# Two layers with PEER experts: tile 2's last 32 value rows move into the second matrix build

### What is the reference?

```python
def peer_ffn(h, w_query, sub_keys, u_tab, v_tab):
    # 8 heads, product keys 2 x 128, top-16 of 256 candidates: 128 experts of 16384 for each token
    xb = h.reshape(-1, PEER_BLOCK, d)          # tiles of 128 tokens
    def block(xt):
        q = (xt @ w_query).reshape(t, PEER_HEADS, 2, PEER_HALF)
        s = jnp.einsum('thpk,pek->thpe', q, sub_keys).astype(jnp.float32)
        ...
        top_s, pos = lax.top_k(cand_s, PEER_TOPK)
        idx = jnp.take_along_axis(cand_i, pos, axis=-1)
        g = jax.nn.softmax(top_s, axis=-1).astype(xt.dtype)
        act = jax.nn.gelu(jnp.einsum('thkd,td->thk', u_tab[idx], xt), approximate=False)
        return jnp.einsum('thk,thkd->td', g * act, v_tab[idx])
```

### What was edited?

Of tile 2's 128 value rows the last 32 (heads 6 and 7) are no longer gathered and added in items 20 to 24 but in slots 2 of item 24 to 1 of item 25, two in a slot, beside the second build (`LATE_AT`, their gathers one slot earlier in `FETCH_AT`). For this stretch they have four buffers, one of which was a u buffer, and the u rows have two in place of three; their diagonals alternate in two places of the `keys` memory, and gates of tile 2 lie in `bmod`'s memory. The build starts at slot 2 of item 24, not 4. ScalarE makes the B one-hots of every second group and VectorE those of the others (before: three of four, and one of four), and VectorE's one-hots stand in front of the dot of their slot. Picks for items 26 and 27 move from items 22 and 23 to item 25, so that items 14 and 18 have one pick each, not two.

```diff
--- before.py
+++ after.py
@@ -47,8 +47,8 @@
 N1 = len(ORDER)
 ORDER = ORDER + [(3, h) for h in range(PH)]
 ITEM = {th: n for n, th in enumerate(ORDER)}
-PICKS = {n: [n + 2] for n in list(range(14)) + list(range(26, NITEM - 2))}
-PICKS.update({14: [16, 17], 15: [18], 16: [19], 17: [20], 18: [21, 22], 19: [23], 20: [24], 21: [25], 22: [26], 23: [27]})
+PICKS = {n: [n + 2] for n in list(range(24)) + list(range(26, NITEM - 2))}
+PICKS[25] = [26, 27]
 N4 = 28
 
 TORD = [0, 2, 1, 3]
@@ -60,10 +60,17 @@
 CHUNK_NO = {tc: i for i, tc in enumerate(CHUNKS)}
 
 V_AT = {}
-for _i in range(PH):
+for _i in range(PH - 2):
     for _m in range(TOPK):
         _at = (ITEM[2, _i] + 1) * TOPK + 5 + 2 * _m
         V_AT[_at // TOPK, _at % TOPK] = _i * TOPK + _m
+Z_LATE = (PH - 2) * TOPK
+LATE_AT, FETCH_AT = {}, {at: [z] for at, z in V_AT.items()}
+for _j in range(2 * TOPK):
+    _at = N1 * TOPK + 2 + _j // 2
+    LATE_AT.setdefault((_at // TOPK, _at % TOPK), []).append(Z_LATE + _j)
+    _at = _at - 1 if _j >= 4 else (N1 * TOPK + 1 if _j == 3 else N1 * TOPK - 8 + _j)
+    FETCH_AT.setdefault((_at // TOPK, _at % TOPK), []).append(Z_LATE + _j)
 NGRP = P // 4
 W0_AT = {}
 for _g in range(NGRP):
@@ -71,9 +78,9 @@
     W0_AT[_at // TOPK, _at % TOPK] = _g
 W1_AT = {}
 for _g in range(NGRP):
-    _at = N1 * TOPK + 4 + _g // 2
+    _at = N1 * TOPK + 2 + _g // 2
     W1_AT.setdefault((_at // TOPK, _at % TOPK), []).append(_g)
-B1_ACT = [sum(i % 4 != 3 for i in range(g + 1)) for g in range(NGRP)]
+B1_ACT = [sum(i % 2 == 0 for i in range(g + 1)) for g in range(NGRP)]
 
 
 def slots():
@@ -82,6 +89,8 @@
     for s in range(NROW):
         if s < N1 * TOPK:
             c = s % 6
+        elif s < N1 * TOPK + 18:
+            c = s % 2
         elif s < N4 * TOPK:
             c = (s - N1 * TOPK) % 3
         else:
@@ -99,9 +108,12 @@
 
 def value_slots():
 
-    v_slot, v_nth, v_prev, used, last = [], [], [], [0] * 4, [None] * 4
+    v_slot, v_nth, v_prev, used, last = [], [], [], [0] * 5, [None] * 5
     for z in range(2 * HK):
-        c = z % 3 if z < HK + (N4 - 1 - N1) * TOPK else z % 4
+        if Z_LATE <= z < HK:
+            c = (0, 1, 2, 4)[z % 4]
+        else:
+            c = z % 3 if z < HK + (N4 - 1 - N1) * TOPK else z % 4
         v_slot.append(c)
         v_nth.append(used[c])
         v_prev.append(last[c])
@@ -111,6 +123,10 @@
 
 
 V_SLOT, V_NTH, V_PREV, V_USES = value_slots()
+U2_LAST = max(s for s in range(N1 * TOPK) if U_SLOT[s] == 2)
+U2_AGAIN = min(s for s in range(N1 * TOPK, NROW) if U_SLOT[s] == 2)
+V4_FIRST = min(z for z in range(HK) if V_SLOT[z] == 4)
+V4_LAST = max(z for z in range(HK) if V_SLOT[z] == 4)
 
 
 def dense_slots():
@@ -236,7 +252,7 @@
         row = [modb[:, AF, :], modb[:, SHF, :], r3[:, 3072:4096]]
         ab1 = [m.rearrange("p (s q n) -> p s q n", s=2, q=4) for m in row]
         u_row = [r3[:, 1024 * i:1024 * (i + 1)] for i in range(4)] + row[0:2] + [r1[:, 1024:2048]]
-        v_row = [modb[:, GM, :], r3[:, 4096:5120], r3[:, 5120:6144], r2[:, 0:1024]]
+        v_row = [modb[:, GM, :], r3[:, 4096:5120], r3[:, 5120:6144], r2[:, 0:1024], r3[:, 2048:3072]]
         d_row = row + [r1[:, 0:1024], r2[:, 1024:2048]]
         w_sp = [r2[:, :].rearrange("p (a t) -> p a t", a=NKEY), r1[:, :].rearrange("p (a t) -> p a t", a=NKEY)]
         fin_row = r5[:, 2048:3072]
@@ -250,6 +266,8 @@
         silu = sb("silu", [P, KD, 2])
         norms = sb("norms", [P, 2 * DEPTH, KD])
         bmod = sb("bmod", [P, DEPTH, MODB])
+        gates2 = bmod[:, :, :].rearrange("p a n -> p (a n)")[:, 0:4 * TOPK]
+        diag_late = keys[:, 0, :, :]
 
         modc = [sb(f"modc{L}", [P, MODB, 2 - L]) for L in range(DEPTH)]
         a_mix = [sb(f"a_mix{L}", [P, KD, 2 - L]) for L in range(DEPTH)]
@@ -328,7 +346,7 @@
         atT_ok = sem("atT_ok")
 
         u_in = [sem(f"u_in{i}") for i in range(7)]
-        v_in = [sem(f"v_in{i}") for i in range(4)]
+        v_in = [sem(f"v_in{i}") for i in range(5)]
         d_in = [sem(f"d_in{i}") for i in range(5)]
         u_free = sem("u_free")
         v_pe = sem("v_pe")
@@ -409,7 +427,10 @@
 
 
         def gg_pre(n):
-            return gg_mem[n >= N1][:, (n % 4) * TOPK:(n % 4 + 1) * TOPK]
+            return (gg_mem[1] if n >= N1 else gates2)[:, (n % 4) * TOPK:(n % 4 + 1) * TOPK]
+
+        def diag_of(z):
+            return diag[:, z % 4, :] if z < Z_LATE else diag_late[:, z % 2, :]
 
         def gg_top(n):
             return gg_mem[n >= N1][:, 64 + (n % 4) * TOPK:64 + (n % 4 + 1) * TOPK]
@@ -612,6 +633,8 @@
                         pool.wait_ge(idx_ok, NITEM * L + n + 1)
                     if s == 4:
                         pool.wait_ge(hn_ok, NT * L + NT)
+                    if s == U2_AGAIN:
+                        pool.wait_ge(v_pe, HK * L + V4_LAST + 1)
                     if s == N4 * TOPK:
                         pool.wait_ge(d_free, NKEY * L + 16)
                     if U_PREV[s] is not None:
@@ -622,6 +645,8 @@
                     zz = z if t == 2 else HK + z
                     if zz == 0:
                         pool.wait_ge(x_ok[L], NT)
+                    if zz == V4_FIRST:
+                        pool.wait_ge(u_free, NROW * L + U2_LAST + 1)
                     prev = V_PREV[zz]
                     if prev is not None and prev >= HK:
                         pool.wait_ge(v_dve, HK * L + prev - HK + 1)
@@ -635,8 +660,8 @@
                     for k in range(TOPK):
                         if n < NITEM:
                             u_row_of(n, k)
-                        if (n, k) in V_AT:
-                            v_row_of(2, V_AT[n, k])
+                        for z in FETCH_AT.get((n, k), []):
+                            v_row_of(2, z)
                         if n > N1 and k >= 4:
                             v_row_of(3, (n - N1 - 1) * TOPK + k - 4)
                     if n > N1:
@@ -960,7 +985,7 @@
                     c = V_SLOT[z]
                     pe.wait_ge(v_in[c], 16 * (V_USES[c] * L + V_NTH[z] + 1))
                     for half in range(2):
-                        ins = pe.matmul(ps[:, half, :], diag[:, z % 4, :], v_row[c][:, half * BIG:(half + 1) * BIG],
+                        ins = pe.matmul(ps[:, half, :], diag_of(z), v_row[c][:, half * BIG:(half + 1) * BIG],
                                         start=(z == 0), stop=(z == HK - 1), skip_group_check=True)
                     ins.then_inc(v_pe, 1)
 
@@ -1009,7 +1034,7 @@
                             ins = turn_gates(ab_f[1][:, a, :], a)
                         ins.then_inc(tr_ps, 1)
                     for k in range(TOPK):
-                        if n == N1 and k == 4:
+                        if n == N1 and k == 0:
                             pe.wait_ge(gd_w, 2 * L + 2)
                             turn_gates(gd_pre[1], 2).then_inc(tr_ps, 1)
                         if (n, k) in V_AT:
@@ -1024,6 +1049,8 @@
                             spread_0(W0_AT[n, k])
                         for g in W1_AT.get((n, k), []):
                             spread_1(g)
+                        for z in LATE_AT.get((n, k), []):
+                            add_row(z)
 
                 pe.wait_ge(tr_ok, 3 * L + 3)
                 pe.wait_ge(w0_ok, NGRP * L + NGRP)
@@ -1178,10 +1205,12 @@
 
                 def make_diag(z):
                     act.wait_ge(w_ok, 2 * PH * L + z // TOPK + 1)
-                    if z >= 4:
+                    if z >= Z_LATE + 2:
+                        act.wait_ge(v_pe, HK * L + z - 1)
+                    elif z >= 4:
                         act.wait_ge(v_pe, HK * L + z - 3)
                     gate = gg_pre(ITEM[2, z // TOPK])[:, z % TOPK:z % TOPK + 1]
-                    act.activation(diag[:, z % 4, :], ident[:], ACT.Copy, scale=gate).then_inc(dg_in, 1)
+                    act.activation(diag_of(z), ident[:], ACT.Copy, scale=gate).then_inc(dg_in, 1)
 
                 def exps(t):
                     act.wait_ge(gd_sub, 2 * L + t + 1)
@@ -1296,7 +1325,7 @@
                             if g == NGRP - 1:
                                 keep_0(g)
                         for g in W1_AT.get((n, k), []):
-                            if g % 4 != 3:
+                            if g % 2 == 0:
                                 one_hots_1(g)
                             if g == 0:
                                 take_gates(1, 2, 2, 3)
@@ -1304,6 +1333,8 @@
                                 keep_1(g - 1)
                             if g == NGRP - 1:
                                 keep_1(g)
+                        for z in LATE_AT.get((n, k), []):
+                            make_diag(z)
                     if n == 28:
                         done_square(0, 2)
                 for i, t in ((1, 0), (2, 1), (3, 3)):
@@ -1466,7 +1497,7 @@
                     t, h = ORDER[n]
                     ct = Count(dve, tk, KSTEPS * (NITEM * L + n))
                     score = [sc_mem[t][:, (2 * h + a) * P:(2 * h + a + 1) * P] for a in range(2)]
```

(12 more changed lines are left out.)

### Where does the old version spend its time?

One profiled execution on the slowest core, in us unless ns is written; L12 is line 12 of the kernel. 1 busy time (PEld: TensorE's weight loads), 2 busy tenths in 40 slices (PEclk: granted clock), 3 DMA queues, 4 the chain that ended last, 5 costly groups with the idle time before them and its releaser, 6 DMA issues.

```text
span 3510.7 us, 27047 instructions
## 1 busy us (share of the span) xinstructions
PE 2599.2 (74%) x7540; PEld 1311.2 (37%) x7540; DVE 2477.0 (71%) x5325; ACT 881.3 (25%) x2089; POOL 1857.3 (53%) x1659
## 2 busy tenths in 40 slices
PE   8999988465564556799998495765654466899993
PEld 3546773222222223544443342322222234444441
DVE  3563447878888877766666528778898887666757
ACT  2003341011125565600000211111156566200000
POOL 0001213778777786344544106777777773445454
PEclk9999999888878878799999797888877797899996
DMA  8662015999999998599999427999999995899997
GB/s 304 239 246 90 1 58 184 332 328 338 335 321 335 350 333 310 202 392 370 404 404 393 141 101 246 343 340 348 345 339 338 335 363 183 335 385 393 399 400 295
DMA packets 295942, 1044.13 MB, mean 297 GB/s; under 512 B 30336, under 2 KB 30720, under 8 KB 295424
## 3 DMA queue, kind: packets, MB, share of 16 engines
q0 software_dynamic: 231744, 847.35, 66.2%
q1 hardware_dynamic: 64064, 195.21, 14.5%
HBM read 1040.34 MB, written 2.10 MB: 297 GB/s over the span
## 4 chain that ended last, share of the span: by engine, by line
DMA 28%; PE 25%; POOL 24%; DVE 11%; issue 10%; ACT 2%; SPq 0%; DVEq 0%; ACTq 0%; POOLq 0%
POOL r L604 16%; DMA r<-peer_v,idx 15%; POOL modb L604 8%; DMA r<-peer_u,idx 7%; PE ps L963 4%; DMA modb<-peer_v,idx 3%; PE ps L814 3%; DVE r L1461 3%; PE ps L746 2%; PE ps L756 2%; DVE ps L1593 2%; PE ps L836 2%; PE ps L983 2%; DMA modb<-peer_u,idx 2%; PE ps L764 2%
## 5 line engine op out<-in xcount | busy, mean ns | idle before, releaser
L604 POOL DMA_INDIRECT r<-peer_u,idx x768 | 863.9, 1125 | 646.4 <-DVE r L1461 278.1
L1461 DVE CUSTOM_DVE_ANT_0 r<-r 128x1024 f32<-128x1024 f32 x768 | 928.1, 1224 | 324.6 <-DMA r<-peer_u,idx 320.2
L963 PE MATMUL ps<-r 128*128 128x512 f32 x680 | 412.5, 739 | 333.1 <-DMA r<-peer_v,idx 307.0
L604 POOL DMA_INDIRECT r<-peer_v,idx x354 | 416.5, 1176 | 307.5 <-DVE ps L1593 223.8
L1035 PE MATMUL ps<-r 128*128 128x512 f32 x1152 | 505.4, 594 | 8.5 <-DMA r<-peer_v 8.5
L1035 PE MATMUL ps<-modb,r 128*128 128x512 f32 x896 | 402.1, 601 | 9.4 <-DMA modb<-peer_v 9.1
L604 POOL DMA_INDIRECT modb<-peer_u,idx x256 | 318.0, 1242 | 135.8 <-issue 72.8
L1461 DVE CUSTOM_DVE_ANT_0 modb<-modb,r 128x1024 f32<-128x1024 f32 x256 | 308.6, 1225 | 77.4 <-DMA modb<-peer_u,idx 75.1
L963 PE MATMUL ps<-modb,r 128*128 128x512 f32 x344 | 204.4, 725 | 214.3 <-DMA modb<-peer_v,idx 196.9
L963 PEld LDWEIGHTS ps<-r 128*128 128x128 f32 x680 | 135.3, 220 | 547.6 <-issue 469.4
L1035 PEld LDWEIGHTS ps<-r 128*128 128x128 f32 x1152 | 219.1, 191 | 285.8 <-issue 272.7
(11 more groups left out here) (196 smaller groups left out, 3403.0 us busy)
## 6 DMA issues: line engine op xcount, KB each, us to landing
r<-peer_v SPq DMA_DIRECT2D x144, 512.0 KB, 6.8
modb<-peer_v SPq DMA_DIRECT2D x112, 512.0 KB, 6.8
r<-w_mod POOLq DMA_DIRECT2D x20, 2048.0 KB, 8.6
r<-w_query SPq DMA_DIRECT2D x8, 2048.0 KB, 12.1
r<-w_qkv SPq DMA_DIRECT2D x6, 2048.0 KB, 11.4
r<-peer_u,idx POOLq DMA_INDIRECT x768, 6.2
r<-w_mod SPq DMA_DIRECT2D x4, 2048.0 KB, 16.1
r<-bias_in SPq DMA_DIRECT2D x3, 2048.0 KB, 11.5
```

Source lines behind the costliest of these rows:

```text
L604: pool.indirect_dma_start(out=dst, out_offset=None, in_=table, in_offset=bass.IndirectOffsetOnAxis(ap=idx[:, t, col:col + 1], axis=0)).the ...
L963: ins = pe.matmul(ps[:, half, :], diag[:, z % 4, :], v_row[c][:, half * BIG:(half + 1) * BIG], start=(z == 0), stop=(z == HK - 1), skip_gr ...
L1461: dve.tensor_tensor_reduce(u_row[c], u_row[c], hx[t], 1.0, 0.0, ALU.mult, ALU.add, out).then_inc(u_free, 1)
```

### How long did it take before?

| | |
|---|---|
| time, median of 3 runs | 3499.12 us (3495.31 to 3508.49) |
| profiled execution | 3512.52 us, its span 3510.7 us |
| PE busy | 2599.2 us (74%) |
| DVE busy | 2477.0 us (71%) |
| ACT busy | 881.3 us (25%) |
| POOL busy | 1857.3 us (53%) |
| HBM read | 1040.34 MB, 297 GB/s over the span |
| last chain | DMA 28%, PE 25%, POOL 24%, DVE 11%, issue 10% |

### What was predicted before the run?

VectorE was to bound the gathers and TensorE the build: 29 us saved a layer, 28 lost in the build and some 3 at tile 3's start, +3 with shared buffers, 6 in all, giving 3505 us (3472 to 3543).

### What happened to the run time?

The edit saved 0.68% of the run time.

The changed kernel takes 3488.02 us (median), the kernel before 3509.77 us: the ratio is 0.9932, with a 95% interval of 0.9912 to 0.9952. Run again beside the kernel before it gave 0.9923 (0.9903 to 0.9943). So the change makes the kernel 0.7% faster, about 22 us, where 6 us slower than the 3499.12 us known then had been forecast.

A forecast was written before the change was run, and what follows sets the result against it.

The forecast's parts named there:

- Saving in items 20 to 23: Gathers before the second build: without value rows VectorE becomes the bound and four items gain about 5 us each, 20 us.
- the 48 us: DMA time a layer of the 32 value rows (16.8 MB) moved into the second build; not all comes off the path.
- Start of the build: Second matrix build: its earlier start was to save 3 us a layer.
- Length of the build: Second build's 16 slots: from 4.7 to 6.5 us each, 76 to 104 us in all, 28 us lost a layer.
- the allowance for waits and clock: Build slot on TensorE: 5.6 us at full clock raised to 6.5 us for a 0.9 clock and waits for diagonals and landings.
- The forecast's own other case: Second build: TensorE holds the full clock, the build takes 93 us, each layer ends 10 us earlier, 3478 us.
- Shared buffers: A little added for buffers shared in the moved stretch, taking the sum from +2 to +3 us a layer.
- Picks: Picks taken out of items 14 and 18 gain perhaps 6 us; two now in item 25 cost tile 3's start some 3 us.

### Why was the prediction wrong?

The forecast was a loss of 6 us; the kernel became 22 us faster, a ratio of 0.9932 (0.9912 to 0.9952). Its mechanism, rows that leave a stretch bound by the DMA and lengthen a build that TensorE bounds, is what the traces show. Three sizes were wrong: the start of the build, its length, and the charge for shared buffers.

**Main cause of the gain.** Most of it comes with the rearranged second build and little with the moved value rows. The change with all 32 rows left in their old place took 3493.51 us, 0.9944 of the kernel before (0.9913 to 0.9975), against 0.9932 and 0.9923 in two measurements of the whole change. These intervals overlap, but the stages say the same: from item 20's first dot to the last value row the two layers together take 1453 us before, 1438 us without moved rows and 1430 us with them. Without moved rows the dense product starts 80.3 and 76.6 us after item 24's first dot in the two layers, against 95.1 and 95.8 us before, and item 24's first dot to tile 3's last value row falls by 8.4 and 9.9 us. More than half of the first and half of the second (5.3 and 4.9 us) is gained from item 31's first dot on, where the dense product and its stream of the value table are over sooner. With only the build two slots earlier the kernel took 0.9977 (0.9956 to 0.9999), so the early start carries a part at most, and the place and split of the one-hots the rest; the picks were moved as well, but no gain from that shows (below). Whether place or split does it was not tried. Nor were the rows moved beside the old build, so what they would gain without the rearrangement is open.

**Saving in items 20 to 23: right, somewhat low.** Forecast: VectorE becomes the bound when value rows are gone, and four items gain 5 us each, 20 us a layer. Measured: 24.3 and 23.0 us a layer, with VectorE busy 19.59 of 20 us. The forecast had rightly set aside the 48 us that the transfers of the moved rows take.

**Start of the build: the first step that failed.** Forecast: 3 us earlier. Measured: the first product comes 3.7 us after item 24's first dot instead of 15.1 and 15.6, so 11.6 us earlier. The 3 us had no working behind them, and two things were missed in the trace of before. The transpose of the gates (L989) stood in TensorE's order behind a value row (L963) that was still landing; the chain of waits has it:

```profile
1380.49 5.34 DMA r<-peer_v,idx
1385.83 0.14 issue
1385.96 3.75 PE ps L963 x4
1389.72 0.23 PE ps L989
1389.97 0.29 ACT r L1196
1390.25 0.03 issue
1390.28 1.88 DVE modb L1576 x7
```

And the build's one-hots (L1576) stand in VectorE's order behind item 24's first five dots (L1461). The fifth waits for its u row too:

```profile
1387.12 1.23 DVE L1461 CUSTOM_DVE_ANT_0 r<-r 128x1024 f32<-128x1024 f32 x1 [2.42 <-DMA r<-peer_u,idx]
...
1390.28 2.14 DVE L1576 TENSOR_SCALAR modb<-iota,r 128x128 f32<-128x128 f32 x8 [1.93 <-ACT r L1196]
```

The fifth dot ends 12.1 us after the first began (1376.28). The dots alone would have held the build that long, and the gates behind the value row held it 1.93 us more. With the build put back by two slots and nothing else altered, no value row is in front any more, and the first product still comes 11.5 us after the dot, behind dots whose u rows land late; that kernel took 3500.39 us, 12 us more than the changed one (0.9967 of before, 0.9940 to 0.9995).

**Length of the build: the term that was mis-sized.** Forecast: 6.5 us a slot at a clock of 0.9 with waits, 104 us, 28 us lost. Measured: 87.9 and 89.2 us, 5.5 us a slot, so 12 and 13 us lost. TensorE was busy 19.5 to 19.8 of 20 us at a granted clock of 0.90 in the first 20 us and of 1.00 after them, and the sum at the full clock, 5.6 us, was right; the allowance for waits and clock was not needed. The forecast's own other case, the full clock and a build of 93 us, gave 10 us a layer and 3478 us. It comes near, partly by luck: it too had the build start only 3 us sooner, and this error is offset by the buffers' cost below. That TensorE's work sets the pace here was tested: with half of the late rows' product left out the kernel took 3466.33 us instead of 3488.02, and the build 82.8 and 79.4 us. That is 5 and 10 us less for 28 us of work left out, as TensorE then waits for VectorE's one-hots (11.7 us in 80). The Trainium skill, in "TensorE: Matmul & The Clock Gate", section "What's actually happening", says that the throttled clock is the default and that activity releases it. The traces of before and after agree, 0.66 with 13.7 of 20 us busy and 1.00 with 19.5. But the high clock also came without a fuller TensorE: with the build rearranged and no rows moved it was 0.83 to 1.00 with 10.4 to 12.3 us busy.

**Start and length together** shift the dense product by 1 us only (96.1 and 97.4 us after item 24's first dot, before 95.1 and 95.8), where the forecast had 25.

**Shared buffers: the term put too low.** Forecast: 1 us a layer for buffers that value rows and u rows share. Measured: item 24's own 16 dots take 85.6 and 87.2 us instead of 67, so tile 3's stream is 19 and 21 us late at item 25. In the build VectorE waits for nothing but u rows (27.9 us in layer 0); GpSimd gathers them behind value rows and waits 17.4 and 13.9 us for TensorE's value products to give their two groups of buffers back. So tile 3's dots take on the pace of TensorE's slots. This is read from the waits, in which the one that ends last is named; no run changed the buffers or the order of the gathers. Some 12 and 10 us of this come back at the end, from item 31's first dot to the last value row (82.5 and 79.5 us instead of 94.6 and 89.1). The dense product ends when it did, 549.1 and 541.7 us after item 24's first dot (before 550.9 and 541.4), so more of this late item runs after it; that this is why it is faster is likely and not shown. From item 24's first dot to the last value row 9.5 and 15.1 us are lost, which leaves 11.4 us a layer of the 24 saved.

**Picks.** Forecast: 6 us a layer gained in items 14 and 18, 3 us lost in item 25. The loss is there (2.6 and 3.8 us). The gain in items 14 to 19 is 3.7 and 0.3 us, within what untouched items differ by. With the picks put back the changed kernel took 3477.45 us, so no gain from moving them shows.

**What the rows are worth.** Against the same rearranged build without them they save 24 to 27 us a layer in items 20 to 23 and lengthen item 24 to the last row by 18 and 25 us: some 4 us a layer net, which the timed ratios (0.9932 and 0.9923 against 0.9944) do not tell from nothing. The DMA's free time in the build was real, but TensorE had to pay there for every row, by its records 1.84 us at the full clock and 59 us for 32 rows, and the build grew from 70 to 88 us.

### What carries over to other kernels?

When work is moved into a stretch where one resource idles, price it on the engine that will be full there, at the full clock as one case: the clock of 0.66 read in the old build did not carry over to the new one. Follow the buffers too: gathers of one stream that wait in the same queue as the moved ones take on the pace of the engine that empties the moved ones' buffers, here 19 us in one item. Look at what stands in each in-order queue ahead of the first instruction of a serial stage; here five dots and one landing value row held the second build back by 15 us, and the rearranged build without a moved value row already took 16 us less than the kernel before, of the 22. A change of several parts should be timed in parts, as the part that gives it its name may not be the one that pays.

### What did the runs show of the hardware that was not expected?

TensorE's granted clock did not follow its busy time alone. In the build of the kernel before it was 0.66 to 0.76 with 11 to 15 of 20 us busy, and with only the build two slots earlier it was alike (0.66 with 13.85 and 13.97). In the changed kernel with all value rows left in their old place, so with the one-hots in front of the dot and evenly split, the picks moved, and the same products in the build as before, it was 0.83, 0.91 and 1.00 with 12.34, 10.36 and 11.10 us busy in layer 0's first 60 us. The values between 0.50 and 1.00 are means over a stretch that has both levels, 1.2 and 2.4 GHz. Shorter stretches of layer 0's build show it, first the kernel before, then the one without moved rows:

```profile
1396.00:1402.00 6.00, 3.15 (x24) 2.83 (x24) 6.00 (x18) 5.15 (x14) 1.88 (x2) 1.00 0.48 162
1403.00:1409.00 6.00, 5.11 (x23) 4.54 (x21) 4.82 (x13) 4.24 (x10) 0.94 (x1) 0.50 0.49 163
...
1413.00:1419.00 6.00, 5.07 (x22) 4.84 (x23) 4.25 (x15) 4.27 (x11) 0.94 (x1) 0.50 0.29 86
```
```profile
1383.00:1402.00 19.00, 8.50 (x69) 7.70 (x67) 18.90 (x55) 15.69 (x38) 4.69 (x5) 1.00 0.37 110
1406.00:1433.00 27.00, 14.16 (x112) 13.03 (x112) 27.00 (x78) 21.31 (x51) 6.57 (x7) 1.00 0.47 134
1434.00:1443.00 9.00, 7.50 (x32) 6.97 (x32) 7.06 (x23) 4.47 (x11) 3.31 (x4) 0.50 0.39 117
```

The kernel before goes to and fro between the levels. The other holds the high one for 19 and 27 us with about half of the time idle, and ends layer 0's build at the low one. A group of eight records takes 1.06 us at the high clock and 2.00 at the low, so a slow clock makes the engine look busier for the same work. Both kernels do the same products of the build, in 70 and 76 us. What holds the clock high in one and not in the other is left open: the front place and the even split were not run apart.
